# Second sample group of latent attention: rotary keys in unused rows of the query tile, one cache issued by GpSimd, steps two heads earlier

## The diff under test

The second group's rotary keys go to partitions 96 to 127 of the prompt query tile `Q`, which no head uses, so GpSimd may issue them before the first group's scores are done. The four samples' keys then lie side by side in the free dimension and the matmul contracts 32 rows and not 128. The copies that set up `qps` become 20 in place of 16. GpSimd issues both halves of sample 7's cache, SyncE those of samples 5 and 6. SyncE loads sample 6's page numbers before the full caches of samples 2 to 4, and no longer loads sample 7's. The steps of the second group stand at heads 9, 11, 13 and 14.

```diff
-SAMPLE_AT = [[3, 5, 7, 9], [11, 13, 15, 16]]
+SAMPLE_AT = [[3, 5, 7, 9], [9, 11, 13, 14]]
+BY_POOL = {5: (), 6: (), 7: (0, 1, 2, 3, 4, 5, 6, 7)}
...
+            def rope_keys(B, i):
+                if B == 0:
+                    return KPT
+                return Q[HK:P, 4 * i:4 * i + 4, :].rearrange("p h t -> p (h t)")
...
-                                keys = KPT[:, q2 * 512:(q2 + 1) * 512] if q2 < 2 else kpeT[:, TP + b:TP + b + 1]
-                            t = mm(ps[HP * i:HP * (i + 1), 0:n], qlat[:, k, b, :] if k < KK else qps[:, b, :], keys,
+                                keys = rope_keys(B, i)[:, q2 * 512:(q2 + 1) * 512] if q2 < 2 else kpeT[:, TP + b:TP + b + 1]
+                                if B:
+                                    keys = keys[HK:P] if q2 == 2 else keys
+                            t = mm(ps[HP * i:HP * (i + 1), 0:n],
+                                   qlat[:, k, b, :] if k < KK else qps[:, b, :] if B == 0 else qps[HK:P, b, :], keys,
...
+        def load_half(eng, b, which, pg, at, done):
+            for n in which:
+                eng.dma_start(CKX[b][n // 4][:, n % 4, at:at + KL],
+                              a["cache_ckv"][bass.ds(pg[n], 1), :, at:at + KL].rearrange("o p f -> p (o f)"))\
+                    .then_inc(done, 16)
...
-            load_kpe(numbers)
+            load_kpe(0, numbers)
             numbers = page_numbers(1)
+            pool.wait_ge(s_kpin, 16 * PAGES * SB)
+            load_kpe(1, numbers)
             pool.wait_ge(s_ck, KK)
             pool.dma_start(out["ckv_p"], ckvT[:, :, 0:TP]).then_inc(s_done, 16)
...
             arrive(pool, ("ss", 0, 1))
-            load_kpe(numbers)
+            for b in range(SB + 1, TS):
+                load_half(pool, b, BY_POOL[b], numbers[b - SB], KL, s_ckin[b])
+            arrive(pool, ("sv", 0))
+            for b in range(SB + 1, TS):
+                load_half(pool, b, BY_POOL[b], numbers[b - SB], 0, s_rowin[b - SB - 1])
             moe(1)
...
-            numbers = numbers[2:4] + [page_numbers(SB + i) for i in range(2)]
+            numbers = numbers[2:4] + [page_numbers(SB + i) for i in range(3)]
             for b in range(2, SB + 1):
                 load_cache(b, numbers[b - 2])
-            numbers += [page_numbers(SB + i) for i in range(2, SB)]
+            by_sp = {b: [n for n in range(PAGES) if n not in BY_POOL[b]] for b in BY_POOL}
             arrive(sp, ("ss", 0, 1))
-            for b in range(SB + 1, TS):
-                load_half(b, numbers[b - 2], KL, s_ckin[b])
+            for b in range(SB + 1, TS - 1):
+                load_half(sp, b, by_sp[b], numbers[b - 2], KL, s_ckin[b])
```

More of the change, by code:

```diff
@@ L1145, in sample_scores @@
                         freed(pe, ("qlt", k))
-                    pe.wait_ge(s_qps, 1 + 4 * SB)
+                    pe.wait_ge(s_qps, 1 + 4 * SB + 4)
                 for i in range(SB):
@@ L1765, in _ @@
                 for g in range(4):
-                    v.tensor_copy(qps[i * DR:(i + 1) * DR, i:TS:SB, g:H:4],
-                                  qpeS[g * DR:(g + 1) * DR, :, i:TS:SB].rearrange("p c b -> p b c"))\
-                     .then_inc(s_qps, 1)
+                    v.tensor_copy(qps[i * DR:(i + 1) * DR, i, g:H:4], qpeS[g * DR:(g + 1) * DR, :, i]).then_inc(s_qps, 1)
+            for g in range(4):
+                v.tensor_copy(qps[HK:P, SB:TS, g:H:4],
+                              qpeS[g * DR:(g + 1) * DR, :, SB:TS].rearrange("p c b -> p b c")).then_inc(s_qps, 1)
             def queries_in():
@@ L2238, in page_numbers, with load_kpe @@
                          for n in range(PAGES)] for b in range(SB * B, SB * (B + 1))]
-            def load_kpe(numbers):
+            def load_kpe(B, numbers):
                 for i in range(SB):
                     for n in range(PAGES):
-                        pool.dma_start(KPT[DR * i:DR * (i + 1), n * PAGE:(n + 1) * PAGE],
+                        at = KPT[DR * i:DR * (i + 1), n * PAGE:(n + 1) * PAGE]
+                        if B:
+                            at = Q[HK:P, 4 * i + n // 2, PAGE * (n % 2):PAGE * (n % 2 + 1)]
+                        pool.dma_start(at,
                                        a["cache_kpeT"][bass.ds(numbers[i][n], 1)].rearrange("o p f -> p (o f)"))\
@@ L2317, in load_cache @@
                         .then_inc(s_ckin[b], 16)
[L2319 to L2324, removed]
             def load_expert(l, e, c, number):
@@ L2418, in _ @@
             load_cache(1, numbers[1])
-            numbers = numbers[2:4] + [page_numbers(SB + i) for i in range(2)]
+            numbers = numbers[2:4] + [page_numbers(SB + i) for i in range(3)]
             for b in range(2, SB + 1):
                 load_cache(b, numbers[b - 2])
-            numbers += [page_numbers(SB + i) for i in range(2, SB)]
+            by_sp = {b: [n for n in range(PAGES) if n not in BY_POOL[b]] for b in BY_POOL}
             arrive(sp, ("ss", 0, 1))
-            for b in range(SB + 1, TS):
-                load_half(b, numbers[b - 2], KL, s_ckin[b])
+            for b in range(SB + 1, TS - 1):
+                load_half(sp, b, by_sp[b], numbers[b - 2], KL, s_ckin[b])
             arrive(sp, ("sv", 0))
-            for b in range(SB + 1, TS):
-                load_half(b, numbers[b - 2], 0, s_rowin[b - SB - 1])
+            for b in range(SB + 1, TS - 1):
+                load_half(sp, b, by_sp[b], numbers[b - 2], 0, s_rowin[b - SB - 1])
             for g in (G_WO, G_WO + 1, G_WO + 3, G_PIN1):
```

## What the kernel has to compute

```python
s = (jnp.einsum('bqhl,bkl->bhqk', q_lat, c_kv)            # 256 latent columns
     + jnp.einsum('bqhr,bkr->bhqk', q_pe, k_pe)) * ATTN_SCALE   # 32 rotary columns
p = jax.nn.softmax(where(mask, s, -inf))
o_lat = jnp.einsum('bhqk,bkl->bqhl', p, c_kv)
...
keys_ckv = concat([cache_ckv[page_table], c_kv])
keys_kpe = concat([cache_kpe[page_table], k_pe])
```

## Baseline

| | |
|---|---|
| median of 3 runs | 791.1 us (784.36 to 793.34) |
| the profiled execution | 788.02 us, span 786.4 us |
| TensorE matmul busy | 734.8 us (93%) |
| GpSimd busy | 55.0 us (7%) |
| bytes moved by DMA | 271.16 MB, mean 345 GB/s |
| chain that ended last, largest shares | PE 43%, DMA 13%, issue 12%, SPq 7% |
| from 425 us on: SyncE's queue in L2300 (a place of the stream not yet used up) for TensorE's expert matmuls L823 | 66.7 us, 14 times |
| from 425 us on: TensorE's scores L1160 for the rotary keys | 1.4 us, once |

### One profiled run, no edit

The page is one execution under the profiler, slowest core; times in us unless marked ns, Lnnn a source line. Parts: engine busy times, 40 slices in busy tenths (PEclk is TensorE's granted clock), DMA queues, the critical chain, the costliest instruction groups (busy, mean ns, idle before and its releaser), DMA issues.

```text
span 786.4 us, 16349 instructions
## 1 busy us (share of the span) xinstructions
PE 734.8 (93%) x6292; PEld 526.0 (67%) x6292; DVE 342.2 (44%) x1014; ACT 205.0 (26%) x499; POOL 55.0 (7%) x99
## 2 busy tenths in 40 slices
PE   9999999999999779899999999999999998788894
PEld 7886677766666546558876667777766665465483
DVE  2688724433333123236366764243333332232346
ACT  2200323421122111132236562144122221111232
POOL 1401000000000000000061720000000000000000
PEclk9999999999999989999999999999999998899898
DMA  9976995999999999999378676998999999999601
GB/s 338 391 234 188 317 423 205 387 421 425 428 423 420 427 425 423 409 420 419 143 264 290 214 215 254 423 425 351 398 426 425 426 422 423 428 423 409 254 1 55
DMA packets 48913, 271.16 MB, mean 345 GB/s; under 512 B 6961, under 2 KB 17409, under 8 KB 28609
## 3 DMA queue, kind: packets, MB, share of 16 engines
q1 hardware_dynamic: 41520, 258.50, 81.1%
q10 hardware_dynamic: 4416, 6.86, 2.7%
q0 software_dynamic: 2896, 4.72, 1.9%
HBM read 262.69 MB, written 3.88 MB: 339 GB/s over the span
## 4 chain that ended last, share of the span: by engine, by line
PE 43%; DMA 13%; issue 12%; SPq 7%; DVE 3%; POOLq 2%; POOL 1%; ACT 1%; DVEq 0%
PE bank L823 11%; DMA ring<-in_moe_w_gate_up 9%; PE bank L659 7%; PE bank L779 7%; PE bank L852 5%; SPq L2350 5%; DMA arena<-in_moe_w_down 4%; PE bank L866 4%; SPq L2346 2%; POOLq L2237 2%; PE bank L796 1%; PE bank L593 1%; PE bank L746 1%; PE bank L995 1%; PE bank L1160 1%
## 5 line engine op out<-in xcount | busy, mean ns | idle before, releaser
L823 PE MATMUL bank<-ring,arena 128*32 128x256 f32 x1088 | 124.6, 398 | 3.7 <-DMA arena<-in_moe_w_gate_up 3.7
L659 PE MATMUL bank<-arena,ring 128*128 128x264 f32 (+1 forms) x440 | 102.4, 388 | 0.6 <-DVE arena L1698 0.6
L659 PE MATMUL bank<-xn_sq,ring 128*128 128x264 f32 x448 | 100.9, 387 | 0.0
L659 PEld LDWEIGHTS bank<-xn_sq,ring 128*128 128x128 f32 x448 | 85.0, 190 | 15.3 <-issue 0.8
L659 PEld LDWEIGHTS bank<-arena,ring 128*128 128x128 f32 x440 | 82.9, 190 | 17.5 <-issue 3.0
L779 PEld LDWEIGHTS bank<-arena 128*128 128x128 f32 x768 | 87.9, 192 | 8.3 <-issue 8.3
L1545 DVE TENSOR_TENSOR arena<-arena,bank 128x128 f32<-128x128 f32 x34 | 9.8, 288 | 188.5 <-ACT arena L2003 188.5
L779 PE MATMUL bank<-arena 128*128 128x128 f32 (+1 forms) x768 | 91.2, 277 | 0.0
L823 PEld LDWEIGHTS bank<-ring,arena 128*32 128x32 f32 x1088 | 62.5, 115 | 26.8 <-issue 10.5
L1563 DVE TENSOR_TENSOR hT<-hT,bank 128x264 f32<-128x264 f32 x144 | 61.6, 429 | 22.6 <-PE bank L877 13.9
L866 PE MATMUL bank<-arena 128*128 128x264 f32 x256 | 63.6, 393 | 2.9 <-issue 2.9
(11 more groups left out here) (293 smaller groups left out, 949.1 us busy)
## 6 DMA issues: line engine op xcount, KB each, us to landing
ring<-in_moe_w_gate_up SPq DMA_DIRECT2D x28, 2048.0 KB, 20.8
ring<-in_stream SPq DMA_DIRECT2D x34, 1024.0 KB, 14.5
ring<-in_moe_w_down SPq DMA_DIRECT2D x26, 1024.0 KB, 21.0
arena<-in_moe_w_down SPq DMA_DIRECT2D x26, 1024.0 KB, 21.9
arena<-in_moe_w_gate_up SPq DMA_DIRECT2D x12, 2048.0 KB, 22.7
xn_sq<-in_moe_w_gate_up SPq DMA_DIRECT2D x10, 2048.0 KB, 21.5
spare<-in_moe_w_gate_up SPq DMA_DIRECT2D x8, 2048.0 KB, 25.4
ring<-in_moe_w_gate_up SPq DMA_DIRECT2D x8, 1024.0 KB, 27.6
```

Of the source, the lines that this page charges most:

```text
L659: t = mm(ps[:, 0:cols], lhs(k), rhs(k), start=(k == 0), stop=(k == n - 1))
L823: t = mm(bank[2 + r][p0:p0 + U, 0:F].rearrange("p (c f) -> p c f", c=2), x, w[i][:, :, k * F + c * P:k * F + (c + 1) * P], start=(k == 0), ...
```

## Forecast, written ahead of the run

TensorE's place in the attention was taken to set when the saturated transfers begin, passing on nearly all of a 9 to 13 us delay; 9.5 us added to 791.1 us gave 800.5 us, range 793.5 to 806.5.

## Timing with the edit

Change in run time: +2.0%.

| | before | changed |
|---|---|---|
| median | 787.73 us (4 runs, 781.8 to 793.34) | 801.11 us (4 runs, 799.77 to 803.55) |
| ratio, 95% interval | | 1.0196 (1.0149 to 1.0242) |
| the profiled execution | 788.02 us, span 786.4 us | 800.01 us, span 798.4 us |

The kernel became 2% slower. The page of the changed kernel: the totals, then the busy tenths, the granted clock and the transfers in 40 slices of 20 us.

A forecast was written before the change was run, and what follows sets the result against it.

The forecast's parts named there:

- TensorE waits at the second group's scores until sample 7 lands, at 465 to 470 us: In the attention, GpSimd's late issue of sample 7 stalls TensorE some 10 to 15 us in place of 1.4.
- TensorE reaches those scores at 454.6 us: In the attention, TensorE reaches the second group's scores in their new place, behind the step at 454.18, at about 454.6 us.
- A net delay of 9 to 13 us, of which some is lost: From attention to the end, nearly all 9 to 13 us passed on, part perhaps lost in slack and catching up: 9.5 added.
- TensorE's place when the experts start sets the end: At 530 to 560 us transfers have slack, so TensorE's place, not the stream's earlier restart, sets when the saturated stretch begins.
- The strongest way to the other side: Sample 7 lands with 5 and 6 at about 454 us, the 1.37 us stall goes, the stream restarts before 478: 788 us.

## Afterwards

### Why the prediction was right in its time and its cause, and where it was off

The prediction was 800.5 us, slower, because GpSimd would issue sample 7 too late for the earlier scores. The measured median is 801.11 us, and the ratio 1.0196 (1.0149 to 1.0242). The time was hit in part by luck, because two errors met: it added 9.5 us to 791.1 us, the median of three runs (800.6, given as 800.5), while the kernel before took 787.73 us over four and the loss is 13 to 15 us (801.11 - 787.73 = 13.4; 1.96% of 787.73 = 15.4).

**The main cause: transfers that land after TensorE asks for them.** GpSimd issues sample 7's cache behind 17.8 us of page-number loading, 32 rotary-key issues and four stores. Its last transposed half landed at 469.5 us, and TensorE, which walks its heads in order, stood still for 9.78 us. With SyncE issuing sample 7 that stall was 1.03 us and the kernel took 793.76 us, a ratio of 1.0103. So about half of the loss is GpSimd's queue by the medians, and 10 of 16 us by TensorE's place in the traces. The rest goes with the earlier steps. Moved to heads 9 to 14 and nothing else, in the kernel before, they cost 0.86% (0.54 to 1.18; 6.5 us in the trace), because the second group's rotary keys land no sooner than before and TensorE waits 5.62 us for them in place of 1.37. The parts overlap rather than add: with GpSimd issuing sample 7 and the steps at their old heads the kernel still took 800.11 us.

**Forecast: TensorE waits at the second group's scores until sample 7 lands, at 465 to 470 us.** This held: it landed at 469.5 us. GpSimd's order was right, but of its sizes three were off and made up for each other: the first cache issue came at 458.7 us (forecast 456.1), the last transposed half was issued 5.0 us later (forecast 6 to 11 us for all eight, at 0.7 us or more each, where they stood about 0.6 us apart), and it took 5.7 us to land, where about 3 us were taken.

**Forecast: TensorE reaches those scores at 454.6 us.** This step failed. It came at 460.0 us. The forecast left out that SyncE loads sample 6's page numbers ahead of the full caches, which delays these by 3.3 us and stalls the first group's scores by 3.54 us; behind that stall these scores took 1.33 us longer. The stall by itself cost no measurable time: with the numbers loaded later the kernel took 801.26 us, and the wait for sample 7 was 11.96 us.

**Forecast: A net delay of 9 to 13 us, of which some is lost.** The term was too small. Measured from GpSimd's first rotary issue, TensorE stands 16.2 us later at the router's last logits, behind the output projection. The parts: 11.9 us of stalls (3.54 + 9.78 - 1.37), 3.1 us of low clock (the first group's scores took 6.78 us in place of 5.45, the second's 7.82 in place of 5.44, of which 0.65 us are the 32-row matmuls), those 0.65 us, and 0.6 us of small waits. The first group's stall and the low clock, together 6.6 us, were missing in the forecast, and the second stall of 9.78 us was a little below its 10 to 15 us, because TensorE came to it 5.4 us late. Behind each stall the first matmuls of 128 by 512 elements took 1.03 us in place of 0.59 us, and the granted clock from 470 to 474 us was 0.56. The page "TensorE: Matmul & The Clock Gate" of the Trainium skill, in its section "HAM oscillation — how this bites in real kernels", describes the same: a wait for a transfer lets the clock fall, and the next matmuls start slow. The traces agree: behind stalls of 3.05 us and more the first matmuls took 1.03 us, behind those of 1.03 to 1.37 us they took 0.59 us.

**Forecast: TensorE's place when the experts start sets the end.** This held, and nothing was absorbed. The delay is 16.2 us at the router's last logits, ahead of the experts, and 16.4 us at the last experts' down projection. Between the two lie 212.5 us in the kernel before, with the transfers mostly saturated, and 210.9 to 212.8 us in the changed kernel and the six others, whatever the delay. The end of the second group's values, which gives places back to the weight stream, did not come earlier in any of these kernels (490 us in place of 478 in the changed one), so what an earlier restart would bring was not tested. But where that restart and TensorE's place differ, the end goes with TensorE: with sample 7 back on SyncE, the page numbers loaded late and the steps early, the values ended 2.0 us later than in the kernel before, the router's last logits came 6.2 us later and the last down projection 6.2 us later.

**Forecast: The strongest way to the other side: the stall goes, and the time is 788 us.** This was not to be had. With sample 7 back on SyncE and the page numbers loaded late, the kernel took 794.96 us. The rotary keys were the next wait, 4.98 us. The forecast of 788 us took the wait for them as gone. They may now be issued before the first group's scores are done, but GpSimd is not free before: the page numbers hold it until 435 us in both kernels, and the new order then loses 2.5 us more in the middle of the 32 issues. With the new place of the keys alone the kernel took 786.07 us, a ratio of 0.9982 (0.9954 to 1.0009).

The profiled spans differ by only 12.0 us, and not by 16.4. That belongs to the one profiled execution of the kernel before, in which the clock was low behind the experts. Its stretch from 741 to 749 us (length, busy us of each engine, clock, DMA share, GB/s) has a granted clock of 0.68:

```profile
741.00:749.00 8.00, 8.00 (x35) 4.53 (x34) 2.15 (x8) 1.59 (x5) 0.00 (x0) 0.68 0.00 1
```

From the last experts' down projection to the end it took 55.1 us, the changed kernel 50.1 us. Six further traces took 49.5 to 52.1 us, whatever was changed. Nearly equal busy times of TensorE thus hide that each execution was slowed by the clock in another place.

### What to carry to other kernels

Before a step is moved earlier, list everything that it waits for, and for each the whole queue of its issuer, register loads and stores included. The step starts when the last of them lands, and taking one away brings only the distance to the next. Freeing a buffer lets a transfer start earlier only if its issuer is idle by then: here GpSimd spent 17.8 us on page numbers first. Where an in-order engine's place sets when a saturated stretch begins, a stall ahead of it is passed on: here 16.2 us of delay at the router were 16.4 us at the last experts. The low clock behind the stall is to be added, here 3.1 us for 13.3 us of stalls.

### What was not expected of the hardware

The low clock behind a stall lasts for different times. In the changed kernel full speed was back about 4 us after the scores began. With the steps at the old heads it stayed at 0.51 for 9.6 us behind a stall of only 4.97 us, with TensorE busy throughout. Both groups' scores together took 18.9 us there and 14.6 us in the changed kernel. That took back most of what the shorter stall had saved: the router's last logits came 1.6 us sooner (135.6 against 137.2 us behind GpSimd's first rotary issue), where 5.3 us less had been waited in all (8.0 against 13.3). What decides between the two was not tried, and each is one trace.

Thirty-two-row matmuls were not cheaper than the zero-padded ones of 128 rows. At full clock a group's first 512 keys took 2.85 us (464.48 to 467.33, steps early and sample 7 by SyncE) against 2.57 us (459.94 to 462.51) in the kernel before. The whole of the group's scores took 6.10 us and, with the new place of the keys alone, 6.09 us, against 5.44 us.

Issuing from a second engine did not give sample 7 a way of its own. Its last half took 5.7 us to land while SyncE's row halves were in flight, where SyncE's own halves took 2.8 us at the median in the kernel before. With those row halves issued 4.9 us earlier it took 2.6 us. The Trainium skill says that there is none, in "DMA: Bandwidth & Descriptors", section "Issuing engines are not separate DMA queues": all transfers share the same 16 engines, and a second issuer saves issue time only. The traces agree as far as they go: the DMA share was 1.00 to 1.07 from 462 to 470 us.
